# Second mixers: attention values as the stationary operand, two heads on two column groups, normalisation moved onto the probabilities

### What is the reference?

```python
# 8 heads, 2 groups of keys: compressed keys, all keys ("selected"), window; the window covers all of the past at 256 tokens
o_nsa = g[..., 0:1] * o_cmp + g[..., 1:2] * o_slc + g[..., 2:3] * o_win      # gates: sigmoid, per token and head
o_fox = softmax(q k^T * scale + F_q - F_k, causal) v                         # 4 heads
o_moba = softmax(q k^T * scale, causal) v                                    # 4 heads
x = x + gate * concat(o_nsa, o_fox, o_moba) @ w_out
```

### What was edited?

- The values become the stationary operand (64 columns wide) and the turned probabilities move: `values(g)` is four matmuls (two instructions each), for t = 0 both heads with 256 columns (all 256 queries), for t = 1 both heads with 128 columns. Head i writes PSUM partitions 64i to 64i + 63 of bank 4. The output is [head features, queries], already turned. It waits for both copies before it starts.
- As a row of the output is now a feature and not a query, 1/sum (times the gate) can no longer be applied there. `norm(g)`, new on both engines, multiplies it onto the probabilities before they are transposed: VectorE takes the reciprocal, multiplies by the gate (g < 8, key "cf"), and scales head 1 (two instructions, 128 and 256 columns); ScalarE waits for "cf" and scales head 0 (two instructions, `Identity` with a scale per row). `turned_probs` waits for these instead of the exponentials.
- `emit(g)`: a copy for g < 4, one addition for 4 to 7 (before: two steps and the gate); for g of 8 and more ScalarE writes `hhi` straight from PSUM (`emit` on ScalarE) and VectorE `hlo`.
- `compressed(t)` is four matmuls with V stationary; the output comes turned. The 16 transposes of `turn_mix` and the copies behind 8 of them are gone; rows of `w_out` are reordered on the way in.

```diff
 # tensor program
-        def turn_mix(a, z, t, b):
...
         def turned_probs(g):
...
-                pe.wait_ge(*A("ex", st, g, i))
+                pe.wait_ge(*(A if i == 0 else V)("an", st, g))
...
         def values(g):
...
-            for i in range(2):
-                val = self.mixer_heads(g, i)[2]
-                pe.wait_ge(*(A if i == 0 else V)("pc", st, g))
-                for t in range(2):
-                    o = ps[:, 4, (i * 2 + t) * 64:(i * 2 + t) * 64 + 64]
-                    if t == 0:
-                        pe.matmul(o, pt[:, i, 0:128], val(0), start=True, stop=True)
-                    else:
-                        pe.matmul(o, pt[:, i, 128:256], val(0), start=True, stop=False)
-                        mm = pe.matmul(o, pt[:, i, 256:384], val(1), start=False, stop=True)
+            pe.wait_ge(*A("pc", st, g))
+            pe.wait_ge(*V("pc", st, g))
+            for t in range(2):
+                for i in range(2):
+                    mm = pe.matmul(ps[64 * i:64 * i + 64, 4, 128 * t:256], self.mixer_heads(g, i)[2](t), pt[:, i, 256 * t:256 + 128 * t],
+                                   start=t == 0, stop=t == 1)
...
         def compressed(t):
-            pe.matmul(ps[:, 5, :], v["PC"][:, t, :], v["VC"].rearrange("p h d -> p (h d)"), start=True, stop=True)\
-                .then_inc(*P.done("oc", st, t))
+            for j in range(4):
+                mm = pe.matmul(ps[:, 5, 128 * j:128 * j + 128], v["VC"][:, j].rearrange("p i d -> p (i d)"), v["PC"][:, t, :],
+                               start=True, stop=True)
+            mm.then_inc(*P.done("oc", st, t))
...
         compressed(1)
         values(10)
-        pe.wait_ge(*V("oc", st, 1))
-        turn_mix(0, 4, 0, 5)
-        turn_mix(0, 4, 1, 0)
         turned_probs(11)
         out(0, range(4), 0, A("pj", st, "E"))
         values(11)
         out(1, range(4), 0, V("pj", st, "E"))
-        pe.wait_ge(*V("em", st, 11))
-        turn_mix(4, 8, 0, 5)
-        turn_mix(4, 8, 1, 2)
         out(0, range(4), 1)
 # scalar program
+        def norm(g):
+            r = g % 2
+            act.wait_ge(*V("cf", st, g))
+            for t, (a, z) in enumerate(((0, 128), (128, 384))):
+                w = self.apb[:, r, 0, a:z]
+                ins = act.activation(w, w, ACT.Identity, scale=self.ari[:, r, 0, t:t + 1], bias=0.0)
+            ins.then_inc(*A.done("an", st, g))
+        def emit(g):
+            act.wait_ge(*P("pv", st, g))
+            act.activation(self.hhi[:, g - 4, :], ps[:, 4, 0:256], ACT.Copy).then_inc(*A.done("eh", st, g))
...
         exps(3)
+        norm(3)
         probs(2)
...
         exps(9)
+        norm(9)
         turned("E", 1)
+        emit(8)
         probs(9)
...
         exps(10)
+        norm(10)
+        emit(9)
         probs(10)
         exps(11)
-        mixed(0, 4, 0, 5)
-        mixed(0, 4, 1, 0)
+        norm(11)
+        mixed(0)
+        mixed(1)
+        emit(10)
         probs(11)
         self.ahead_act(act, n0 + 15)
         self.ahead_act(act, n0 + 16)
-        mixed(4, 8, 0, 5)
-        mixed(4, 8, 1, 2)
+        emit(11)
 # vector program
+        def norm(g):
+            r, ri = g % 2, self.ari[:, g % 2, :, :]
+            dve.wait_ge(*A("ex", st, g, 1))
+            if g < 8:
...
+                step(dve.reciprocal(ri, self.ars[:, r, :, :]), "ri", st, g)
+                step(dve.tensor_tensor(ri, ri, sg4[:, :, :, g % 4, 1 + g // 4], ALU.mult), "cf", st, g)
+            else:
+                step(dve.reciprocal(ri, self.ars[:, r, :, :]), "ri", st, g)
+                V.at["cf", st, g] = V.n
+            for t, (a, z) in enumerate(((0, 128), (128, 384))):
+                w = self.apb[:, r, 1, a:z]
+                ins = dve.tensor_scalar(w, w, ri[:, 1, t:t + 1], None, ALU.mult)
+            ins.then_inc(*V.done("an", st, g))
...
         maxima(3)
         emit(1)
         zz(1)
         blocks(0)
+        norm(3)
         probs(2)
         blocks(1)
         self.ahead_dve(dve, n0 + 8)
         maxima(4)
...
         emit(2)
         turned("D", 0)
+        norm(4)
         probs(3)
         chunk("F", 7)
         self.ahead_dve(dve, n0 + 9)
         maxima(5)
         emit(3)
+        norm(5)
         probs(4)
         self.ahead_dve(dve, n0 + 10)
         maxima(6)
         emit(4)
         self.ahead_dve(dve, n0 + 11)
         dve.memset(v["HTv"], 0.0)
         dve.memset(v["KC"], 0.0).then_inc(*V.done("pads", st))
+        norm(6)
         probs(5)
         self.ahead_dve(dve, n0 + 12)
...
+        norm(9)
         maxima(10)
         probs(9)
         emit(8)
         compressed(0)
+        norm(10)
         maxima(11)
         emit(9)
         probs(10)
         compressed(1)
-        mixed(0, 4, 0, 5)
-        mixed(0, 4, 1, 0)
+        norm(11)
+        mixed(0)
         emit(10)
+        mixed(1)
         probs(11)
```

More of the change, by code:

```diff
@@ L2347, in mixer_tiles @@
         v["HTk"], v["KC"] = self.rsc(960, [128, 2, 30]), self.rsc(1020, [128, 2, 16])
-        v["VC"] = self.view(self.ireg, self.att_at + 960, [128, 8, 64])
+        v["VC"] = self.view(self.ireg, self.att_at + 960, [128, 4, 2, 64])
+        v["mixT"] = self.hT[:, 0:4, :]
         v["sg"] = self.frt(0, [128, 2, 24])
@@ L2423, in out @@
                 wh = self.whi[:, m, 512 * i:512 * i + 512]
-                if i == 0:
-                    pe.wait_ge(*A("hhi", (st, "o"), kt, t))
-                    pe.wait_ge(*V("hlo", (st, "o"), kt, t))
+                if kt == 0:
+                    pe.wait_ge(*A("hhi", (st, "o"), t))
+                    pe.wait_ge(*V("hlo", (st, "o"), t))
+                elif kt >= 4 and t == 0:
+                    pe.wait_ge(*A("eh", st, kt + 4))
+                    pe.wait_ge(*V("em", st, kt + 4))
                 if t == 0 and i == 0:
@@ L2751, in gelu, with mixed @@
             ins.then_inc(*A.done("HT", st))
[L2753 to L2756, removed]
+        def mixed(t):
+            cols = slice(128 * t, 128 * t + 128)
+            act.wait_ge(*V("oc", st, t))
+            act.activation(self.hhi[:, 0:4, cols], v["mixT"][:, :, cols], ACT.Copy).then_inc(*A.done("hhi", (st, "o"), t))
         chunk("A", 4)
@@ L2782, in mixer_act @@
         ins.then_inc(*A.done("du", st))
+        norm(0)
         exps(1)
+        norm(1)
         probs(0)
@@ L2890, in emit @@
         def emit(g):
-            r = g % 2
-            src = ps[:, 4, 0:256].rearrange("p (i t d) -> p i t d", i=2, t=2)
-            ri = self.ari[:, r, :, :]
+            src, dst = ps[:, 4, 0:256], v["mixT"][:, g % 4, :]
             dve.wait_ge(*P("pv", st, g))
[L2895 to L2899, removed]
-            else:
[L2901 to L2911, removed]
-                    step(dve.tensor_tensor(tmp, src, cf, ALU.mult), "em", st, g)
-                    step(dve.tensor_tensor(dst, tmp, dst, ALU.add))
+            if g < 4:
+                dve.tensor_copy(dst, src).then_inc(*V.done("em", st, g))
+            elif g < 8:
+                dve.wait_ge(*V("em", st, g - 4))
+                dve.tensor_tensor(dst, src, dst, ALU.add).then_inc(*V.done("em", st, g))
+            else:
+                dve.wait_ge(*A("eh", st, g))
+                dve.tensor_tensor(self.hlo[:, g - 4, :], src, self.hhi[:, g - 4, :].bitcast(F32), ALU.subtract).then_inc(*V.done("em", st, g))
         def turned(x, j):
@@ L2932, in blocks, with mixed @@
                                       p.unsqueeze(2).to_broadcast([128, 8, 15]), ALU.add).then_inc(*V.done("A", st))
-        def mixed(a, z, t, b):
-            cols, src = self.mixed_cols(a, z, t, b)
-            dve.wait_ge(*A("hhi", (st, "o"), a, t))
-            dve.tensor_tensor(self.hlo[:, a:z, cols], src, self.hhi[:, a:z, cols].bitcast(F32), ALU.subtract)\
-                .then_inc(*V.done("hlo", (st, "o"), a, t))
+        def mixed(t):
+            cols = slice(128 * t, 128 * t + 128)
+            dve.wait_ge(*A("hhi", (st, "o"), t))
+            dve.tensor_tensor(self.hlo[:, 0:4, cols], v["mixT"][:, :, cols], self.hhi[:, 0:4, cols].bitcast(F32), ALU.subtract)\
+                .then_inc(*V.done("hlo", (st, "o"), t))
         self.ahead_dve(dve, n0 + 1)
@@ L3015, in mixer_dve @@
             dve.tensor_copy(v["KC"][rows, g, 0:15], ps[rows, 5, 15 * g:15 * g + 15])
-        dve.tensor_tensor(v["VC"], ps[:, 5, 64:128].unsqueeze(1).to_broadcast([128, 8, 64]),
-                          self.bd.unsqueeze(2).to_broadcast([128, 8, 64]), ALU.mult).then_inc(*V.done("KC", st))
+        src, own = ps[:, 5, 64:128].unsqueeze(1).to_broadcast([128, 4, 64]), self.bd.rearrange("p (i j) -> p i j", i=2)
+        for i in range(2):
+            ins = dve.tensor_tensor(v["VC"][:, :, i, :], src, own[:, i].unsqueeze(2).to_broadcast([128, 4, 64]), ALU.mult)
+        ins.then_inc(*V.done("KC", st))
         self.ahead_dve(dve, n0 + 13)
@@ L3196, in mixer_columns, with mixed_rows @@
             + r(1304, 512) + r(1816, 256) + r(2588, 256) + r(2076, 512))
+def mixed_rows():
```

(1 more changed line is left out.)

32 lines of the change are left out of this document (19 added, 13 removed).

### What did one profiled run look like?

The page is one execution under the profiler, slowest core; times in us unless marked ns, Lnnn a source line. Parts: engine busy times, 40 slices in busy tenths (PEclk is TensorE's granted clock), DMA queues, the critical chain, the costliest instruction groups (busy, mean ns, idle before and its releaser), DMA issues. The chain is left out here.

```text
span 1454.8 us, 20313 instructions
## 1 busy us (share of the span) xinstructions
PE 1411.6 (97%) x8078; PEld 1212.7 (83%) x8078; DVE 1143.7 (79%) x1567; ACT 773.9 (53%) x1111; POOL 38.1 (3%) x47
## 2 busy tenths in 40 slices
PE   8998999999999999999999999999999999999997
PEld 7886888998788887788788888888888787888886
DVE  6797788889789987776778987889878676787653
ACT  7547545764456543755565553555535655555441
POOL 0021000000000000100000000000000100000000
PEclk9999999999999999999999999999999999999999
DMA  9123366998667878534347869678686441476550
GB/s 357 59 87 107 133 244 259 350 362 316 231 246 271 333 277 320 204 132 145 116 158 303 334 239 348 239 295 320 268 316 251 174 153 65 145 290 227 178 202 29
DMA packets 58109, 330.33 MB, mean 227 GB/s; under 512 B 6752, under 2 KB 7312, under 8 KB 28560
## 3 DMA queue, kind: packets, MB, share of 16 engines
q1 hardware_dynamic: 56400, 325.93, 59.7%
q10 hardware_dynamic: 1616, 3.12, 0.6%
HBM read 327.95 MB, written 1.07 MB: 226 GB/s over the span
## 5 line engine op out<-in xcount | busy, mean ns | idle before, releaser
L344 DVE TENSOR_TENSOR wlo<-raw,whi 128x2048 fp32r<-128x2048 f32 (+2 forms) x236 | 533.6, 2265 | 79.3 <-ACT whi L337 77.7
L337 ACT ACTIVATE whi<-raw 128x2048 fp32r<-128x2048 f32 (+2 forms) x236 | 445.8, 1894 | 136.3 <-PE ps L1622 88.3
L1374 PE MATMUL ps<-hreg_r,whi 128*128 128x512 f32 x1504 | 359.3, 391 | 0.4 <-DVE mix L1557 0.4
L1374 PEld LDWEIGHTS ps<-hreg_r,whi 128*128 128x128 f32 x1504 | 276.6, 188 | 54.5 <-DVE mix L1557 0.6
L385 DVE CUSTOM_DVE_ANT_0 adaw<-adaw,crow,colp 128x1024 f32<-128x1024 f32 x144 | 182.5, 1280 | 39.8 <-DMA adaw<-in_wada 39.6
L1383 PEld LDWEIGHTS ps<-hreg_r,wlo 128*128 128x128 f32 x1504 | 192.5, 191 | 7.0
L1383 PE MATMUL ps<-hreg_r,wlo 128*128 128x256 f32 x1504 | 195.6, 283 | 0.0
L1551 ACT ACTIVATE mix<-ps 128x512 f32<-128x512 f32 x93 | 55.5, 597 | 213.4 <-PE ps L1383 212.6
L1614 PE MATMUL ps<-whi,ireg_r 128*128 128x512 f32 x416 | 129.5, 392 | 0.5 <-ACT ireg_r L1508 0.5
L1618 PE MATMUL ps<-wlo,ireg_r 128*128 128x512 f32 x416 | 128.3, 389 | 0.0
L1622 PE MATMUL ps<-whi,ireg_r 128*128 128x512 f32 x416 | 128.2, 389 | 0.0
(11 more groups left out here) (419 smaller groups left out, 1789.7 us busy)
## 6 DMA issues: line engine op xcount, KB each, us to landing
raw<-in_wu SPq DMA_DIRECT2D x182, 1024.0 KB, 5.7
adaw<-in_wada SPq DMA_DIRECT2D x144, 512.0 KB, 5.1
raw<-in_wx SPq DMA_DIRECT2D x48, 1024.0 KB, 6.5
greg<-gates SPq DMA_DIRECT2D x6, 512.0 KB, 6.8
raw<-in_wu SPq DMA_DIRECT2D x4, 568.0 KB, 6.1
raw<-in_wu SPq DMA_DIRECT2D x2, 544.0 KB, 5.1
x<-in_x SPq DMA_DIRECT2D x2, 512.0 KB, 4.2
out<-hreg SPq DMA_DIRECT2D x2, 512.0 KB, 2.6
```

What stands on the lines that cost most here:

```text
L337: act.activation(self.whi[:, m, 0:width], self.raw[:, n % NRAW, 0:width], ACT.Copy).then_inc(*self.A.done("hi", n))
L344: dve.tensor_tensor(self.wlo[:, m, 0:width], self.raw[:, n % NRAW, 0:width], self.whi[:, m, 0:width].bitcast(F32), ALU.subtract).then_inc( ...
L1374: pe.matmul(self.ps[:, b, :], self.whi[:, m, c:c + 128], self.hboth[:, kt], start=kt == 0, stop=False)
```

### How fast was the old version?

| what | us |
|---|---|
| median of 3 runs (1454.99 to 1455.75) | 1455.02 |
| the profiled execution, its own time | 1456.59 |
| its span, first to last instruction | 1454.8 |
| TensorE busy / weight load busy | 1411.6 / 1212.7 |
| VectorE / ScalarE / GpSimd busy | 1143.7 / 773.9 / 38.1 |
| granted clock of TensorE, share of full speed | 0.994 |

### Did it help?

The kernel needs nearly the same time, 0.21% more.

The changed kernel takes 1458.63 us (median of 20 runs) against 1455.11 us for the kernel before on the same chips: ratio 1.0021, 95% interval 1.0013 to 1.0030, so 3.1 us slower (1.9 to 4.4); the two medians lie 3.5 us apart, and the ratio's 3.1 is used below. The forecast was 1458.4 and slower. The profiled execution's own time is 1456.67 us, its span 1454.8 us, the same span as before by chance: this execution came 2.1 us earlier to the first mixer, through code that is the same in both kernels. In the eleven profiles of this document the first mixer's first `scores` starts between 609.5 and 613.8 us, so a span differs by up to 4 us before the change is reached. The comparison is therefore made inside the mixers.

What follows compares the result with a forecast made beforehand. TensorE was looked at first, but the VectorE and ScalarE ring was to take over; despite 5.9 us saved a layer, 2 x 1.7 = 3.4 us more gave 1458.4 against the 1455.02 median, range 1448 to 1466.

Steps and rivals of the forecast that it cites:

- TensorE's saving: Cheaper `values` 4.0 us, `turn_mix` gone 1.7, `compressed` 0.2: 5.9 us a layer less work on TensorE.
- The unit prices: Assumed costs per group: ScalarE's scaling 0.80 us, VectorE's scaling of head 1 0.5 us.
- the ring: VectorE and ScalarE, from group 3: maxima, exponentials, reciprocal, scaling, copy, `hi`, `lo`, next maxima; 8.8 us, taking over from TensorE.
- The steps: First mixer worked forward group by group on the old kernel's time scale; stretch ends 1.4 us late, 1.7 with semaphore waits.
- A fall of the clock: TensorE's clock drops because `turned_probs` and `values` come too late; some 10 us more, chance 0.02.
- Two signs that did not come: Signs of a right forecast: `values` takes 0.9 to 1.0 us; L2604 waits about 2.5 us.
- TensorE stays the bound: Faster rival: scaling chain fits before TensorE arrives, TensorE bounds until group 7; 3.2 us a layer saved, 1448.6, chance 0.18.
- the margin in group 3: ScalarE's copy of group 3 against TensorE's arrival at `values(2)`: estimated equal to 0.1 us.
- One after the other: Slower rival: column groups of `values` run in sequence, 0.64 us more per `values`, 3.2 a layer, 1464.8, chance 0.17.

Runs made afterwards that it cites:

- e1: Changed kernel without the scaling of the probabilities on both engines (output then lacks the division by sums and the gates of two attention branches): 1443.83 us.
- e3: Changed kernel with only the order of the four `values` matmuls altered, both of head 0, then both of head 1: 1458.84 us.
- e7: Changed kernel plus twelve transposes of the identity into a free bank, in TensorE's wait ahead of the second compression matmuls: 1458.16 us.
- e2: Changed kernel, same work, scaling of groups 1 to 8 moved behind the previous group's copy (on ScalarE mostly also behind a split): 1451.30 us.
- e8: Changed kernel with e2's late scaling, a reordered tail (output projection pieces ahead of group 11's work) and `lo` splits moved earlier on VectorE: 1445.51 us.
- e9: Changed kernel with the new tail order alone, scaling of groups 0 to 8 left between exponentials and copy: 1453.01 us.

### Why was the prediction right?

- **TensorE's saving.** Forecast 5.9 us a mixer; e1 shows 5.5 in the mixer that kept the full clock, and 6.6 by its ratio. A group of `values` was taken at 1.0 us and 0.28 saved. It is 0.80 and about 0.15 around it, so 0.33: from the second to the third `scores` it is 8.76 us where it was 9.11. The rule of the Trainium skill, "TensorEngine Tiling (Array Packing)", Key Properties, that a change of tiling drains TensorE, agrees: the chunk ahead takes 2.90 to 2.95 for 2.83 and the transposes behind 0.59 for 0.54. That is some 0.1 on the way in and 0.05 on the way out, at and below the low end of the 0.1 to 0.2 I took. `values` waits for two copies now in place of one at its start, and no run takes that apart from the drain.
- **The unit prices.** ScalarE's scaling 0.81 (forecast 0.80), VectorE's 0.55 (0.5), the ring 8.75 (8.8).
- **The steps** (forecast, then measured on the same scale): `values(2)` 645.1, 644.9; maxima of group 4 649.1, 648.9; end of the `lo` of group 5 666.85, 666.3; L2604 674.7, 674.2; `values(7)` 692.5, 692.3; `values(8)` 696.75, 696.5; transposition of group 11 2.5 us late, 2.0; `out` 2.4 late, 2.1. All come 0.2 to 0.5 us earlier than forecast, so the stretch is 0.9 to 1.0 longer in place of 1.4 to 1.7. The working rounded its hand-overs up; no run takes these few tenths apart.
- **The total**, 1458.6 for 1458.4, is nearer than the steps are, and that is in part luck: the two stretches explain 1.9 us of the measured 3.1 and of the forecast 3.4. The two profiles don't locate the other 1.2; it lies within the interval. A fall of the clock that nothing hides, as in the second mixers of e3 and e7, costs 1.4 to 1.6 us and is not in the profile kept of the changed kernel, whose execution is 2.0 us under the median. That such falls make up the 1.2 is likely and not shown.
- **Two signs that did not come.** `values` was to take 0.9 to 1.0 us and takes 0.80. L2604 was to wait about 2.5 us; L2595 does not wait at all. TensorE waits earlier, at `values(4)` and the second compression matmuls, and these run slowly at the fallen clock, so that it arrives when `hidden(1)` is done; with the clock kept up in e7 it waits 1.24.
- **The rivals.** "TensorE stays the bound" fell: the margin in group 3 was as thin as said (ScalarE's copy ends at 642.74, `values(2)` starts at 642.84), and the ring took over from group 4. "One after the other" fell at the first row of `values`, and e3 shows that not even the order of the heads matters. 
- **The mechanism.** The prediction said that both engines have room for the scaling and that its price is its place. e2 bears that out: with all the work still there but off the chain, `scores` up to group 9 come within 0.1 us of where they are without any scaling. It also wrote of a ring of 8.8 us that "has taken over". The length was right for the order as written; read as a load, it would mislead whoever wants to mend the kernel, since e2 shows a chain.
- **What the prediction had wrong.** A fall of the clock got a chance of 0.02, because the longest new wait was under 3 us. It did fall in both mixers of the changed kernel, behind two shorter waits. It cost 0.2 us there, and 1.4 to 1.6 where it came behind L2595's wait (e3, e7), and not 10.

### What carries over to other kernels?

Before an engine is called the bound, ask of each new step whether it must stand where it stands: the scaling cost 4.1 us a mixer more between the exponentials and a copy that waits for nothing of it than it did behind that copy and a split. Where latency is left at the end of a stage, put ready matmuls ahead of the waiting ones, and move the splits of their weights with them. A saving on the busiest engine is worth what the engines beside it can follow: 5.5 us alone, 3.7 beside the longer chain.

### What did the runs show of the hardware?

**TensorE's clock fell behind waits of 0.6 to 2.1 us.** Windows of the changed kernel around the second compression matmuls of the first mixer:

```profile
656.00:661.00 5.00, 3.41 (x31) 2.85 (x29) 2.40 (x8) 4.21 (x13) 0.00 (x0) 1.00 0.58 210
661.00:664.40 3.40, 1.29 (x14) 0.78 (x13) 2.44 (x2) 3.00 (x3) 0.00 (x0) 1.00 0.00 0
664.40:667.70 3.30, 3.30 (x17) 2.98 (x18) 3.27 (x5) 1.72 (x8) 0.00 (x0) 0.53 0.73 248
```

After waits of 1.59 and 2.12 us (the rows of TensorE's waits above) the granted clock is 0.53, about the lower of the two levels, 1.2 GHz, and sixteen compression matmuls take 3.26 us in place of 1.90. In the kernel before, one wait of 1.27 us at this place left it at 1.00. The fall is not fixed by the code: in e1 the same wait of 1.76 us was followed by a fall in the second mixer and not in the first (98.67 and 97.09 in its windows), and so in e8. In e2 the first mixer kept its clock there and lost it in the tail, at 706.7, behind waits of 1.13 and 0.57 us. Each time the two mixers of one execution are 1.6 us apart. That is why stretches are compared by the mixer that shows 1.00. The changed kernel and e9 have none, but there the fall is the hidden one, which cost 0.2 us.

**Two column groups run side by side whatever the order**, 0.80 and 0.81 us for eight instructions in the changed kernel and in e3.
